# A hybrid conv / S5 / Fourier layer on eight cores: tokens rolled per core, the S5 branch by weighted chunk sums and a scan over the core's own tokens

### What is the reference?

```python
h_x = _rmsnorm(x, g_pre[l]) * (1 + sc_x) + sh_x
h_c = _rmsnorm(ctx, g_pre[l]) * (1 + sc_c) + sh_c
xa, ba, ca, za, u, zb, f, zc, gl = _split_proj(h_x @ w_in[l])
u_c = h_c @ w_in[l][:, U_OFF:U_OFF + W_SSM]
for d in range(2):
    rev = d == 1
    disc = _zoh(lam_re[d], lam_im[d], log_dt[d], b_re[d], b_im[d])   # a, q * b
    cr, ci = _scan_states(u_c_g, *disc, None, rev)     # x[t] = a x[t-1] + (q b) u[t]
    edge = 0 if rev else -1
    xr, xi = _scan_states(u_x_g, *disc, (cr[:, edge], ci[:, edge]), rev)
    ys_x.append(_readout(xr, xi, c_re[d], c_im[d]))    # Re(c x)
y = gelu(ys_x[0] + ys_x[1] + ssm_d * u)
y = (y @ glu_wa) * sigmoid(y @ glu_wb) * silu(zb)
ya = (ba * conv3(ca * xa) * silu(za)) @ proj_a
yb = y @ proj_b
yc = ((fft2(f).real @ fourier_w) * silu(zc)) @ proj_c
g = sigmoid(gl)
o = (g[0] * ya + g[1] * yb + g[2] * yc) @ w_out
x = x + gt_x * _rmsnorm(o, g_post)
```

### What was edited?

Each core gets `x` rolled so that its own tokens stand first, so they need no load and no mask of their own. The host lays out lambda, B, C and D by state (two groups of 64 states on the 128 partitions) and, for each block of 8 groups, in one piece. A step now has two half steps, one for each direction. The state products have 159 columns: 56 chunks of other cores' tokens, 32 of the context, and 71 windows of eight that slide over the core's own tokens. VectorE reads these products in PSUM: it sums the far chunks with weights, corrects the first eight own tokens by the state that enters, and scans over the own tokens. The readout multiplies the states with `c` alone. Taps, powers of `c` and the tables in DRAM are gone. (NO is 56, NC 32, NG 11, NW 71, NQ 159, TO 64, L 8, EXT 4, PB 2.)

```diff
+    own_order = np.arange(128).reshape(GU, H).T.reshape(-1)
+    pieces = [w_in[half * 1024:(half + 1) * 1024, COL["u"] + b * 128 + own_order]
...
-    maps = [dict(shared, xo=np.ascontiguousarray(x[0, i * TO:(i + 1) * TO]), **core_tables(i)) for i in range(NCORES)]
+    maps = [dict(shared, x=np.ascontiguousarray(np.roll(x, -i * TO, 1)), **core_tables(i)) for i in range(NCORES)]
...
-        sp.dma_start(xon[:, :], xo).then_inc(x_in[TT + CT], 16)
...
-STATE_0, STEP = max(U_END[0], U_END[1]) + 6, 7.3
+STATE_0, STEP = max(U_END[0], U_END[1]) + 6, 7.2
...
-        put(max(U_END[b], state[2 * b - 1] if b else 0) + 1, "load", b)
-        state[2 * b] = max(state[2 * b], U_END[b] + 7)
-    put(state[0] - 4, "weights", 0)
-    put(state[0] - 4, "taps", 0)
+        put(max(U_END[b], state[2 * b - 1] + 2 if b else 0) + 1, "load", b)
+        state[2 * b] = max(state[2 * b], U_END[b] + 6)
+        state[2 * b + 1] = max(state[2 * b + 1], state[2 * b] + 6)
+    put(state[0] - 2, "turned", 0)
     for s in range(NB):
-        put(state[s], "state", s)
-        put(state[s] + 5, "y", s)
+        put(state[s], "state", 2 * s)
+        put(state[s], "turned", 2 * s + 1)
+        put(state[s] + 2, "state", 2 * s + 1)
         if s < NB - 1:
-            put(state[s] + 6, "weights", s + 1)
-            put(state[s] + 6, "taps", s + 1)
+            put(state[s] + 2, "turned", 2 * s + 2)
+        put(state[s] + 6, "y", s)
...
+        def turned_weights(n):
+            pe.wait_ge(bp_done, n + 1)
+            if n:
+                pe.wait_ge(v_done, n)
+            for ri in range(2):
+                for q in range(PB):
+                    last = tr(vp[:, (2 * ri + q) * 128:(2 * ri + q + 1) * 128], Bp[:, ri, q, :], ident[:, :])
+            last.then_inc(vt_ps, 1)
+        def states(n):
+            s, d = n // 2, n % 2
+            b, half = s // 2, s % 2
+            pe.wait_ge(u_in, 16 * (b + 1))
+            pe.wait_ge(v_done, n + 1)
+            if n:
+                pe.wait_ge(s_rd, n)
+                pe.wait_ge(y_cp, b)
             else:
                 pe.wait_ge(u_sb, 2)
...
+            for q in range(PB):
+                for ri in range(2):
+                    for side in range(2):
+                        p = slice(64 * side, 64 * side + 64)
+                        last = mm(s_bank[p, q, ri, 0:NQ], VT[:, n % 2, ri, q, p], U[:, GB * half + 2 * q + side, :],
+                                  start=True, stop=True)
+            last.then_inc(s_ps, 1)
+        def readout(s):
             b, half = s // 2, s % 2
+            pe.wait_ge(own_sb, b + 1)
+            pe.wait_ge(cz_done, b + 1)
+            pe.wait_ge(x_done, s + 1)
+            for q in range(PB):
+                p = slice(32 * (PB * half + q), 32 * (PB * half + q) + 32)
+                dst = y_bank(b)[p, :]
+                mm(dst, perm[:, p], yT[:, b, :], start=True, stop=False)
                 for d in range(2):
+                    for ri in range(2):
+                        xs = X[:, s % 2, PB * d + q, ri, :].rearrange("p (r k) -> p k r", k=L)
+                        xs = xs[:, ::-1, ::-1] if d else xs
+                        last = mm(dst, Cz[:, EXT * half + PB * d + q, ri, :], xs, start=False, stop=(d == 1 and ri == 1))
...
+        def chunk(b):
+            act.wait_ge(cz_done, b)
+            act.wait_ge(bq_done, b)
+            act.dma_start(bcs[:, :, :, :].rearrange("p k c h -> p (k c h)"), ssm_bc[b]).then_inc(bc_in, 16)
+        def read_columns(b):
+            act.wait_ge(bc_in, 16 * (b + 1))
+            if b:
+                act.wait_ge(y_ps, 2 * b)
+            for ri in range(2):
+                for side in range(2):
+                    p = slice(64 * side, 64 * side + 64)
+                    last = cp(Cz[p, :, ri, H * side:H * side + H], bcs[p, 2 + ri, :, :], 1.0 - 2.0 * ri)
+            last.then_inc(cz_done, 1)
+        def weights_out(n):
+            act.wait_ge(vt_ps, n + 1)
+            if n > 1:
+                act.wait_ge(s_ps, n - 1)
+            cp(VT[:, n % 2].rearrange("p r q c -> p (r q c)"), vp[:, :]).then_inc(v_done, 1)
...
+        windows = uP[:, :]
+        windows = bass.AP(tensor=windows.tensor, offset=windows.offset, ap=[list(windows.ap[0]), [1, L], [1, NW]])
...
+            st.link(cp(uP[:, L - 1:L - 1 + TO], bank[:, 0, 0:TO]))
+            cp(yT[:, b, :], bank[:, 0, 0:TO], dtab[:, b:b + 1]).then_inc(own_sb, 1)
+            cp(uS[:, :, 0:NO], by_place(bank[:, 0, TO:T]))
+            cp(uS[:, :, NO:NO + NC], by_place(bank[:, 1, 0:TC])).then_inc(u_sb, 1)
-            act.dma_start(u_dram[:, b * TU:(b + 1) * TU], uS[:, :]).then_inc(u_out, 16)
+            st.link(cp(uS[:, :, NO + NC:NQ], windows))
+            act.dma_start(u_dram[b].rearrange("l p n -> p l n"), uS[:, :, :]).then_inc(u_out, 16)
...
+        def block_weights(b):
+            pool.wait_ge(bc_in, 16 * (b + 1))
+            c = slice(2 * EXT * b, 2 * EXT * b + 2 * EXT)
+            qr, qi = (QQ[:, ri, c].unsqueeze(2).to_broadcast([128, 2 * EXT, H]) for ri in range(2))
+            flat = Bt[:, :, :, :].rearrange("p r q m -> p (r q m)")
+            br, bi = (flat[:, ri * 2 * EXT * H:(ri + 1) * 2 * EXT * H].rearrange("p (c h) -> p c h", h=H) for ri in range(2))
+            tt(Bq[:, 0], bcs[:, 0], qr, ALU.mult)
+            tt(Bq[:, 1], bcs[:, 1], qr, ALU.mult)
+            tt(br, bcs[:, 1], qi, ALU.mult)
+            tt(bi, bcs[:, 0], qi, ALU.mult).then_inc(bq_done, 1)
+            pool.wait_ge(bq_done, b + 1)
+            tt(Bq[:, 0], Bq[:, 0], br, ALU.subtract)
+            tt(Bq[:, 1], Bq[:, 1], bi, ALU.add).then_inc(bb_done, 1)
+            pool.wait_ge(bb_done, b + 1)
+        def decays(s):
+            if s:
+                pool.wait_ge(x_done, s)
+            g.tensor_copy(RZ[:, :, :, :], R8[:, EXT * s:EXT * s + EXT, :].unsqueeze(2).to_broadcast([128, EXT, 2 * L, L]))\
+             .then_inc(rz_done, 1)
         def u_load(b):
             pool.wait_ge(u_out, 16 * (b + 1))
             if b:
-                pool.wait_ge(s_ps, 2 * b)
...
+                pool.wait_ge(s_ps, 4 * b)
+            pool.dma_start(U[:, :, :].rearrange("p g n -> p (g n)"),
+                           u_dram[b].rearrange("l (h g) n -> (l h) (g n)", g=GU)).then_inc(u_in, 16)
...
+        pool.wait_ge(h_done, KD)
+        g.tensor_copy(ho[:, :, :], h[:, :, 0:TO]).then_inc(ho_done, 1)
...
-            for t, side in ((ho[:, k, :], 0), (h[:, k, T:TU], 1), (h[:, k, 0:T], 0)):
+            for t, side in ((h[:, k, T:TU], 1), (h[:, k, 0:T], 0)):
...
+        ladder(A, L)
+        for _ in range(3):
+            tt(a6, a6, a6, ALU.mult)
+            squared(a5, a4)
+        cpy(PH[:, :, 0, 1], a5)
+        link(cpy(PH[:, :, 1, 1], a4))
+        ladder(PH, L - 1)
...
+        ladder(p64, NCORES - 1)
...
+        def state_weights(n):
+            s, d = n // 2, n % 2
+            dve.wait_ge(bb_done, s // 2 + 1)
+            if n:
+                dve.wait_ge(vt_ps, n)
+            c = slice(EXT * s + PB * d, EXT * s + PB * d + PB)
+            cb = slice(EXT * (s % 2) + PB * d, EXT * (s % 2) + PB * d + PB)
+            shape = [128, PB, L, H]
+            ar, ai = ((A[:, c, ri, 0:L] if d else A[:, c, ri, L - 1::-1]).unsqueeze(3).to_broadcast(shape) for ri in range(2))
+            br, bi = (Bq[:, ri, cb, :].unsqueeze(2).to_broadcast(shape) for ri in range(2))
+            by = lambda q: q.rearrange("p q (l h) -> p q l h", h=H)
+            tt(by(Bp[:, 0]), br, ar, ALU.mult)
+            tt(by(Bp[:, 1]), br, ai, ALU.mult)
+            tt(by(Bt[:, 0]), bi, ai, ALU.mult)
+            link(tt(by(Bt[:, 1]), bi, ar, ALU.mult))
+            tt(Bp[:, 0], Bp[:, 0], Bt[:, 0], ALU.subtract)
+            tt(Bp[:, 1], Bp[:, 1], Bt[:, 1], ALU.add).then_inc(bp_done, 1)
+            dve.wait_ge(bp_done, n + 1)
+        def pieces(s, d):
+            n = 2 * s + d
+            dve.wait_ge(s_ps, n + 1)
+            c = slice(EXT * s + PB * d, EXT * s + PB * d + PB)
+            local = s_bank.rearrange("p q r n -> p (q r) n")
+            far_ = local[:, :, 0:NG * L]
+            near = local[:, :, NG * L + (L - 1) * d:NG * L + (L - 1) * d + TO]
+            near = near[:, :, ::-1] if d else near
+            near = near.rearrange("p c (k r) -> p c r k", r=L)
+            for part in range(2):
+                tt(SE[:, part, :].rearrange("p (c n) -> p c n", c=EXT), far_,
+                   E8[:, c, part, :].unsqueeze(2).to_broadcast([128, PB, 2 * NG, L]), ALU.mult)
+            for part in range(2):
+                last = tt(SZ[:, part, :].rearrange("p (c r k) -> p c r k", r=L, k=L), near,
+                          PH[:, c, part, :].unsqueeze(2).to_broadcast([128, PB, 2 * L, L]), ALU.mult)
+            last.then_inc(s_rd, 1)
+            dve.wait_ge(s_rd, n + 1)
+            v.tensor_reduce(U4[:, :, d].rearrange("p a q r g -> p a (q r g)"), SE[:, :, :].rearrange("p a (m j) -> p a m j", j=L),
+                            mybir.AxisListType.X, ALU.add)
```

(214 more changed lines are left out.)

564 lines of the change are left out of this document (119 added, 445 removed).

### What did one profiled run look like?

One profiled execution on the slowest core, in us unless ns is written; L12 is line 12 of the kernel. 1 busy time (PEld: TensorE's weight loads), 2 busy tenths in 40 slices (PEclk: granted clock), 3 DMA queues, 4 the chain that ended last, 5 costly groups with the idle time before them and its releaser, 6 DMA issues.

```text
span 859.8 us, 9827 instructions; the slowest of 8 cores (845.5 to 859.8 us)
## 1 busy us (share of the span) xinstructions
PE 739.0 (86%) x3584; PEld 321.4 (37%) x3584; DVE 503.2 (59%) x1240; ACT 218.1 (25%) x527; POOL 161.0 (19%) x238
## 2 busy tenths in 40 slices
PE   0367987899999999999999999999889687797874
PEld 0023733333343444444455464443344332322211
DVE  2514389355018789779777468778788779510001
ACT  2566215311110331231231313312311341100001
POOL 0000018101012520420320303311330230102300
PEclk9997997788888899999999999999999987787887
DMA  8998999999998799999978878989888999999994
GB/s 270 317 337 276 332 331 312 284 317 309 344 327 297 208 313 302 267 301 317 293 232 267 252 230 268 284 304 315 227 287 282 284 254 345 343 321 338 345 348 148
DMA packets 47123, 252.00 MB, mean 293 GB/s; under 512 B 8604, under 2 KB 11396, under 8 KB 20132
## 3 DMA queue, kind: packets, MB, share of 16 engines
q1 hardware_dynamic: 33872, 231.24, 82.9%
q0 software_dynamic: 7584, 12.73, 5.9%
q10 hardware_dynamic: 5620, 7.42, 2.8%
HBM read 240.22 MB, written 6.95 MB: 287 GB/s over the span
## 4 chain that ended last, share of the span: by engine, by line
PE 45%; DVE 24%; DMA 15%; issue 7%; ACT 6%; POOL 1%; SPq 1%; DVEq 0%; ACTq 0%; POOLq 0%
PE acc L553 14%; DMA wslot<-stream 10%; PE up L506 7%; DVE t L1285 3%; PE acc L439 3%; PE acc L551 3%; PE states L574 3%; PE up L507 3%; DVE X L1392 3%; ACT S L677 3%; DVE Cp L1311 3%; DMA craw<-ssm_c_im 3%; DVE Cp L1284 2%; DVE S L1367 2%; PE states L506 2%
## 5 line engine op out<-in xcount | busy, mean ns | idle before, releaser
L553 PE MATMUL acc<-wslot,ho 128*64 128x512 f32 x768 | 201.8, 654 | 2.2 <-DMA wslot<-stream 2.2
L506 PE MATMUL up<-h,uslot 128*128 128x512 f32 x224 | 131.4, 670 | 0.6 <-DVE h L1186 0.6
L972 POOL DMA_DIRECT2D M<-Tl x128 | 64.8, 514 | 288.6 <-DVE Tl L1339 264.4
L553 PEld LDWEIGHTS acc<-wslot,ho 128*64 128x64 f32 x768 | 50.3, 145 | 97.7 <-issue 92.0
L439 PE MATMUL acc<-wslot,cs 128*2 128x512 f32 x384 | 60.3, 700 | 16.7 <-DMA wslot<-stream 16.7
L506 PEld LDWEIGHTS up<-h,uslot 128*128 128x128 f32 x224 | 35.5, 196 | 92.4 <-issue 89.9
L507 PE MATMUL up<-h,uslot 128*128 128x256 f32 x224 | 69.9, 395 | 0.0
L507 PEld LDWEIGHTS up<-h,uslot 128*128 128x128 f32 x224 | 44.6, 199 | 57.5 <-issue 57.5
L677 ACT ACTIVATE S<-states 64x64 f32<-64x64 f32 (+1 forms) x192 | 45.1, 267 | 74.7 <-PE states L574 73.4
L1357 DVE TENSOR_TENSOR Z<-PH,S 128x384 f32<-128x384 f32 x16 | 9.1, 570 | 92.4 <-ACT S L677 92.4
L1436 DVE TENSOR_TENSOR o<-o,gate 128x512 f32<-128x512 f32 x2 | 1.4, 692 | 93.5 <-ACT sq L793 93.5
(11 more groups left out here) (302 smaller groups left out, 1025.8 us busy)
## 6 DMA issues: line engine op xcount, KB each, us to landing
wslot<-stream SPq DMA_DIRECT2D x204, 1024.0 KB, 10.6
uslot<-u_stream SPq DMA_DIRECT2D x16, 512.0 KB, 10.5
xn<-x SPq DMA_DIRECT2D x4, 1024.0 KB, 11.7
M<-Tl POOLq DMA_DIRECT2D x128, 32.0 KB, 5.8
tab<-tab_dram ACTq DMA_DIRECT2D x16, 200.0 KB, 3.7
u_dram<-uS ACTq DMA_DIRECT2D x8, 384.0 KB, 6.6
U<-u_dram POOLq DMA_DIRECT2D x64, 48.0 KB, 6.9
cn<-ctx SPq DMA_DIRECT2D x2, 1024.0 KB, 20.4
```

The lines of the kernel that those rows point to most:

```text
L506: mm(bank[:, 0, :], w, h[:, k, 0:T], start=(k == 0), stop=(k == KD - 1))
L553: last = mm(acc[64 * hh:64 * hh + 64, a % 2, :], xs(k), w[:, kk, hh * 512:hh * 512 + 512], **f)
L972: pool.dma_start(M[H * j:H * j + H, :, :], Tl[:, :, (L - 1 - j) * H:(L - 1 - j) * H + 128]).then_inc(m_in, 16)
```

### How long did it take before?

| what | value |
|---|---|
| time, median of 3 runs (lowest to highest) | 863.43 us (857.26 to 864.22) |
| the profiled execution's span (slowest of 8 cores; cores 845.5 to 859.8) | 859.8 us |
| PE, DVE, ACT, POOL busy | 739.0, 503.2, 218.1, 161.0 us |
| DMA moved, mean rate | 252.00 MB, 293 GB/s |
| packets; under 512 B | 47123; 8604 |
| chain that ended last | PE 45%, DVE 24%, DMA 15%, issue 7%, ACT 6% |
| stores of the tables (`tab_dram<-C`, `<-B`, `<-Ar`, `<-Ai`) | 1024 + 1024 + 576 + 576 KB |
| loads of a step's table (`tab<-tab_dram`) | 16 of 200 KB |
| placing of the taps (`M<-Tl`) | 128 of 32 KB |
| loads of B and C (`braw`, `craw`), of the own tokens (`xon`) | 4 of 512 KB, 512 KB |

### What was expected?

From 260 to 340 us TensorE was taken to set the pace, so its stops there add to the end. The sum was 863 - 20 - 14 - 22 + 78 - 7 = 878 us; predicted 876 us, range 845 to 905.

### Faster or slower?

Change in run time: +9.1%.

The kernel takes 939.58 us (median; lowest 936.98) where the kernel before takes 857.59 us on the same chip: a ratio of 1.091, 95% interval 1.084 to 1.099. It is slower by about 80 us. In some executions one die runs at a lower granted clock and takes several per cent longer (the kernel after took 995.7 and 1001.2 us in two of its five); the ratios leave these out, and where the profiled execution was such a one, a core of the other die is read. The profiled execution spans 935.1 us, and the cores lie between 932.1 and 935.1 us. In it PE is busy 720.4 us (739.0 before), DVE 343.3 (503.2) and ACT 128.9 (218.1), and 244.88 MB are moved (252.00). Every engine has less to do, and the end is later.

What follows compares the result with a forecast made beforehand.

Steps and rivals of the forecast that it cites:

- the place where PE stops: At the transposes of weights 2s+2, directly behind state products 2s+1, PE waits for DVE's weights, 6 us each time.
- The length of a stop: DVE's operations between state products and next weights: 1.1 + 0.8 + 0.8 + 0.6 + 2.5 = 5.8 us, with handovers 6 us.
- Thirteen steps in the PE-bound stretch give 78 us: PE's 6 us stops for the chunk weights, in thirteen steps where PE sets the pace, add 78 us.
- the stops of the last steps: Behind the PE-bound stretch the weights are waited for anyway, so stops there add nothing to the 78 us.
- The front: Ahead of the PE-bound stretch, loads of B, C and own tokens, table stores and transposes go: 20 us less.
- PE's work per step: Taps and Toeplitz products go, state products grow but run as pairs, readout shrinks: about 1 us less per step, 14 us.
- The waits for VectorE that go: PE's waits of taps and readout for DVE, 260 to 700 us, save 22 us; old waits later give back some 7.
- The strongest way to the other side: PE's stop is half as long because the pieces cost less, and the lighter front gives 30 us: about 835 us.

### Why was the prediction wrong?

It forecast 876 us (its own sum gives 878), range 845 to 905, where the time was 939.6 us, 1.091 of before. It put "slower" at 0.50, and the place where PE stops was the right one. The size was not, and by more than one term.

**The main cause.** The transposes of the next weights stand directly behind the state products in PE's order, while VectorE makes these weights only after it has read those products. PE stops 15 times for 5.4 us, 80.6 us in all, and runs at the low clock for about 5 us behind each stop. With the transposes two units later (a unit is 1 MB of weights and the products that use it) and nothing else changed, the kernel took 0.973 of the time before instead of 1.091: 101 us. With the stops kept but filled by useless products the clock stayed at 1.00 and the kernel took 1.054, 32 us less: this part is the clock. In the Trainium skill, "TensorE: Matmul & The Clock Gate", Part 1 says that the gate is half open after idle time and opens with activity, and its section on HAM oscillation shows a loop whose every round starts at the low clock after a wait for DMA. This trace agrees, with a wait for VectorE in DMA's place: a main unit takes 3.61 us behind the stop and 1.87 ahead of it.

**The length of a stop.** The prediction summed VectorE's work between the products and the weights to 5.8 us, with handovers 6 us, from durations of other operations of the same size. Measured: two of 352 elements at 520 ns, two of 256 at 415, the reduction at 886, two of 128 at about 0.3 us, six of 256 at about 0.4; 5.4 us of waiting. This was right within a tenth.

**The step that failed first: "Thirteen steps in the PE-bound stretch give 78 us".** This term priced a stop by PE's idle time alone. A stop costs 5.4 us and some 2.6 us more in the products behind it, and moving the transposes away gained 101 us. That the stops of the last steps are free was wrong too: there were 15. That the idle time alone came to 80.6 us, so near to 78, is luck: 13 stops of 6 us and 15 of 5.4 us make nearly the same.

**A term that was left out.** The exchange of `U` (the inputs of the state products) through DRAM was not in the sum, though its rows became 636 bytes long and its bytes 1.66 times as many. The write takes 23.8 us instead of 6.6 and the load 7.3, and before the last block the order leaves six units (seven before) between the products that make `u` and those that use it, units of the adaLN weights, which PE went through in 7 us (740.0 to 747.0 us). PE waited 29.4 us. Without the last load the change took 16 to 21 us less; with the transposes moved, it was 21 us.

**Savings that were too large.** The prediction took off 63 us: 20 in the front, 14 of PE's work, 22 and 7 of old waits. With both new waits away the kernel took 0.949 of the time before, so what was left of the savings is 44 us, 19 less. Its single terms:

- The front, 20 us through 5.7 MB that are no longer moved and the transposes that go. PE began on the first matrix of the branches, `xa`, at 164.5 to 166.6 us instead of 184.1 to 192.6, 18 to 28 us earlier. As forecast or a little more; it was not isolated by a run.
- PE's work per step, 1 us less, 14 us in all. The pairs did run together and the taps went, but the transposes and the readout take a little longer than before: at full clock the groups of a step take 5.8 us in the timeline, where those of before took 5.5. This saving did not come. (By busy time, in which products that overlap count twice, a step went from 6.9 us in the kernel before to 6.3 with both waits away, 0.5 us less.)
- The waits for VectorE that go, 22 us from 260 to 700 us and 7 behind. The old ones are gone, 30.8 us over the whole run on the slowest core, and in their places 2.2 us are left for the readout. But what PE no longer does or waits for is in part a longer wait for the weight stream: with both new waits away its main units wait 35.1 to 52.1 us for it, before 12.9 to 32.5 us. The sum had no such term.

So the miss of some 65 us is 23 of the stops (101 for 78), 16 to 21 of `U`, and 19 of the savings. These parts are differences of the same few runs, so that they add up is no further proof.

The strongest way to the other side, a stop half as long and a lighter front that end at 835 us, named the number that the kernel with the transposes moved came to (0.973, some 838 us), but it took another road there: the stop had its full length and vanished by its place.

### What carries over to other kernels?

Where an engine that sets the pace hands data to another one and takes back something that this one makes in order behind it, look at what lies between the two places in its own order; two units of other work there were worth 101 us of 940. Price a stop of TensorE at its idle time plus what the products behind it lose at the low clock, here half as much again, and count it once for every time it comes back. Count a saving only as far as the next limit allows it: here the weight stream took part of it back. When a layout in DRAM changes, price its write anew, and compare the round trip with the shortest distance that the order leaves, where PE's units are the quickest. And compare PE's work before and after by the same measure, either the timeline or the busy time.

### What did the runs show of the hardware?

- Behind a stop of 5.4 us TensorE works at 1.2 GHz for about 5 us (granted clock 0.50 from 422.9 to 427.6 us): a main unit 3.61 instead of 1.87 us. The useless products of 128 columns in its place kept it at 2.4 GHz in every one of the windows from 260 to 660 us. The Trainium skill's page "TensorE: Matmul & The Clock Gate" (Part 1) puts the ramp at under 1% of a typical kernel's span. Here it comes 15 times, and the run with the stops filled shows 32 of 940 us, 3.4%: for this kernel the measurement decides.
- A write of 636 KB from SBUF to DRAM in rows of 636 bytes took 23.8 us beside the weight stream, one of 384 KB in rows of 3,072 bytes 6.6 us, and the load of the 636 KB in rows of 5,088 bytes 7.3 us. Rows and bytes changed together, so their shares are open. The Trainium skill, "DMA: Bandwidth & Descriptors", says under queues, rings and completion order that each DMA engine takes turns between its queues packet by packet. If so, a write of many small packets waits behind as many of the stream's. The three landings do not contradict it, but no run here isolates it.
- VectorE and ScalarE lost a third of their work and more (VectorE from 503 to 343 us, ScalarE from 218 to 129) while the kernel got slower by 9%.
- Pairs of products on the two halves of TensorE's columns run together: 16 instructions of 159 columns took 1.30 us where 16 of 96 columns over the whole width took 1.92 us.
